# Memory's second load one weight tile sooner, three reorderings on ScalarE and VectorE, and one raw weight pair fetched later

## The chip, the cores and the metric

The kernel runs on the 8 cores of one Trainium2 chip as one program. Each core has a matrix engine (TensorE, PE in the profile, with its weight loads as PEld), VectorE (DVE), ScalarE (ACT), GpSimd (POOL), and SyncE (SP), which here only issues transfers. The time is the device time of the slowest core, in microseconds. Every core reads its inputs and all weights from HBM by itself; the cores don't talk to each other.

## The reference

It is one step of a two-layer streaming encoder over a prompt of 512 tokens and a sample of 64. Cut to what the change touches:

```python
for i in range(DEPTH):                                   # two layers
    hp = rmsnorm(xp, pre_norm[i])
    mk_p, mv_p = project_mem(mem_prompt, mem_norm[i], w_mem_kv[i])   # 256 memory tokens, every layer anew
    q, k, v, qm, z = split_cols(hp @ w_in[i], widths)
    o  = sb_prompt(q, k, v)  if i == 0 else  swa_prompt(q, k, v, bias, sink)
    om = mem_attend(qm, mk_p, mv_p)
    xp = xp + rmsnorm((concat([o, om]) * silu(z)) @ w_out[i], post_norm[i])
```

All matrix products are fp32. The memory tokens are the same in both layers; their norm gain and their weights are not.

## The kernel before

**Who does what.** Cores 0 to 6 each take 64 tokens of the prompt with the keys before them (the branch "prompt"), core 7 takes the sample and the first 64 prompt tokens ("sample"). Both branches come from one function, `emit`, with a `Shape` that holds their tables. What follows is the prompt branch.

**High and low parts.** In the first layer fp32 products are made from two rounded parts. For a weight tile `w` (128 x 1024, 512 KB) ScalarE writes the high part (`split_hi`, line 1237, tile `w_hi`), and GpSimd or VectorE the rest (`split_lo`, lines 710 and 1536, tile `w_lo`); TensorE multiplies high by high, high by low and low by high. Activations are treated the same way: for memory, `mh_hi` comes from ScalarE (`round_mem`, line 1262) and `mh_lo` from VectorE (`mem_rest`, line 1508), eight pieces each; for the tokens it is `round_x` and `rest_x`. Around the end of the first layer (tiles 68 to 87) all low parts are VectorE's.

**The order of the weights.** 88 tiles are loaded through a ring of six slots (`RING`), so tile w's load waits until TensorE is done with tile w-6. Tiles 0 to 7 are memory's first projection, then come values, gates, queries, keys; tiles 64 to 79 are the output projection of the first layer: for output block m, half c. Blocks 0 to 3 have their halves c = 0 in tiles 64 to 67 and c = 1 in 68 to 71; then tiles 72, 73 are block 4, 74, 75 block 5, 76, 77 block 6 and 78, 79 block 7. Tiles 80 to 87 are memory's second projection (`mem_project(1)`): four key tiles, then two pairs of value tiles. The tables count from `T_OUT0` = 64, so an entry 13 is tile 77.

**SyncE's queue** is written out in `sync`. It is strictly in order: a wait holds up all that stands behind. Memory is loaded a second time (`mem_again`), since its place was used in between for the first layer's values; it waits until the last head is done with them (`o_ready`).

**The second layer's weights** aren't split. They come in 27 "raw pairs" of 1 MB (`load_raw`). The first three are loaded during the heads (`early_raw`), the rest follow tile 87, each when its place is free. Pair 3 and 4 are wanted by the second layer's first query product. Behind pair 13 the relative bias (1.15 MB) is read back, which VectorE masks (`mask_bias`, line 1824) before the first window scores.

**ScalarE and VectorE at the end of the first layer.** For each output block m ScalarE copies the sum out of PSUM (`yT`, line 1393), VectorE adds its second part (line 1751), ScalarE squares it (line 1240). Behind block m, ScalarE splits the tiles in `hi_behind[m]`, VectorE those in `lo_behind[m]`. Memory's pieces are rounded by ScalarE behind the square of block 4 (pieces 0 to 3, ahead of that block's tiles) and behind block 5's tiles (4 to 7); VectorE makes `mh_lo` of pieces 0 to 3 behind block 5 and of 4 to 7 behind block 6's tile, by `rest_behind`. TensorE's first tile of the second memory projection wants, in this order: high parts, `w_lo` of tile 80, and at its end `mh_lo` 0 to 7.

**The second layer's order** is a list made by `layer1_order`, walked by all engines. A gate z is multiplied out (`z1`), copied by VectorE (`z_tok`, line 1844), transposed by TensorE (`z1t`), and turned into silu in three steps, `gate1` to `gate3` (VectorE lines 1849, 1852, 1856), with ScalarE's exponentials and logarithm between.

**The start.** ScalarE's queue holds the token rounding (`round_x`), the token squares (`square_x`), whose sum is wanted at the third block of values, and the splits of tiles 6 to 9, in an order written by hand.

## Time and profile before

| | us |
|---|---|
| median of 3 runs | 462.17 |
| lowest and highest | 461.69, 464.72 |
| the profiled execution | 462.77 |
| its span on the slowest core, 4 | 461.2 |
| spans of the prompt's other cores (0, 1, 2, 3, 5, 6) | 454.9, 460.1, 460.6, 457.9, 458.7, 457.8 |
| span of the sample's core, 7 | 445.0 |
| TensorE busy on core 4 | 440.2 |

The profile is one execution, shown for its slowest core unless a row says otherwise; times in it run from the first instruction. Matmuls are pipelined, so "busy" is not "at full rate". The granted clock (PEclk) is a share of 2.4 GHz: 1.00 or 0.50. "[1.16 <-DMA w_in<-weights]" behind a row is the time that its engine stood idle before it, and what ended that. A timeline row with "x4" is four alike, with their time together.

### The profile page before, as it was taken

The page shows a single profiled execution, that of the slowest core. Times are in us where ns is not written, and L with a number is a line of the kernel's source. Part 1 is how long each engine was busy: PE and PEld are TensorE (multiplying, and loading weights), DVE is VectorE, ACT ScalarE, POOL GpSimd, SP SyncE. Part 2 cuts the span into 40 slices and gives each one's busy share as a digit, 9 for nine tenths or more (in the row PEclk, how much of TensorE's full clock was granted, in tenths as well). Part 3 has the DMA queues.
Part 4 walks back from the last instruction along what each step waited for, and adds up shares of the span by engine and source line. Part 5 has one row for each costly group of instructions (what it writes and reads, how often), then busy time and mean ns, then how long its engine had stood idle before and what let it go on. Part 6 is the DMA issues. An engine that isn't in the chain of part 4 may idle for free.

```text
span 461.2 us, 8745 instructions; the slowest of 8 cores (445.0 to 461.2 us)
## 1 busy us (share of the span) xinstructions
PE 440.2 (95%) x3082; PEld 394.9 (86%) x3082; DVE 292.1 (63%) x514; ACT 186.8 (40%) x307; POOL 133.4 (29%) x60
## 2 busy tenths in 40 slices
PE   5989999999999999999999999999997999999993
PEld 3989999997999889999999999999996998665672
DVE  3888511344985778777788777788658751365523
ACT  4775312254142444544454543445565200034311
POOL 0000444497232833566433665330000000000000
PEclk9999999999999999999999999999997999999997
DMA  7997222477022632664433244354894899999921
GB/s 206 284 335 237 94 92 93 142 224 228 2 92 89 224 103 100 204 230 161 147 131 103 105 149 137 104 179 120 295 297 181 253 335 339 339 355 315 318 112 29
DMA packets 28556, 86.27 MB, mean 187 GB/s; under 512 B 5348, under 2 KB 8476, under 8 KB 28252
## 3 DMA queue, kind: packets, MB, share of 16 engines
q1 hardware_dynamic: 24692, 83.95, 55.5%
q10 hardware_dynamic: 3816, 1.70, 1.4%
q8 instruction: 27, 0.44, 0.4%
q14 instruction: 21, 0.17, 0.1%
HBM read 82.18 MB, written 4.64 MB: 188 GB/s over the span
## 4 chain that ended last, share of the span: by engine, by line
PE 73%; DVE 10%; DMA 7%; ACT 4%; issue 3%; SPq 1%; DVEq 0%; ACTq 0%
PE ps L729 72%; DMA w_in<-weights 7%; PE ps L732 2%; DVE prompt_sig L1640 1%; ACT prompt_w_hi L1237 1%; DVE prompt_w_lo L1536 1%; ACT prompt_prob L1455 1%; DVE prompt_carry L1717 1%; DVE prompt_sig L1641 1%; DVE prompt_sb_e L1700 1%; DVE prompt_sp_lo L1713 1%; SPq L587 1%; DVE prompt_bias L1824 1%; DVE prompt_yT L1496 1%; DVE prompt_mh_lo L1508 0%
## 5 line engine op out<-in xcount | busy, mean ns | idle before, releaser
L710 POOL TENSOR_TENSOR prompt_w_lo<-w_in,prompt_w_hi 128x1024 fp32r<-128x1024 f32 x56 | 133.2, 2406 | 178.3 <-ACT prompt_w_hi L1237 99.8
L729 PE MATMUL ps<-prompt_h,prompt_w_hi 128*128 128x384 f32 (+1 forms) x448 | 135.5, 376 | 0.0
L1237 ACT ACTIVATE prompt_w_hi<-w_in 128x1024 fp32r<-128x1024 f32 x87 | 90.0, 1051 | 54.3 <-DMA w_in<-weights 54.2
L729 PE MATMUL ps<-prompt_h,prompt_w_lo 128*128 128x192 f32 (+1 forms) x352 | 102.1, 290 | 0.0
L729 PEld LDWEIGHTS ps<-prompt_h,prompt_w_hi 128*128 128x128 f32 x448 | 83.3, 188 | 7.8
L729 PEld LDWEIGHTS ps<-prompt_h,prompt_w_lo 128*128 128x128 f32 x352 | 66.8, 190 | 4.6
L729 PE MATMUL ps<-prompt_w_hi,prompt_h 128*128 128x256 f32 x384 | 68.9, 281 | 0.7 <-DVE prompt_w_lo L1536 0.7
L729 PEld LDWEIGHTS ps<-prompt_w_hi,prompt_h 128*128 128x128 f32 x384 | 59.3, 188 | 1.3 <-issue 1.3
L729 PE MATMUL ps<-prompt_w_lo,prompt_h 128*128 128x256 f32 x192 | 54.1, 282 | 0.0
L1536 DVE TENSOR_TENSOR prompt_w_lo<-w_in,prompt_w_hi 128x1024 fp32r<-128x1024 f32 x31 | 38.2, 1247 | 11.1 <-ACT prompt_w_hi L1237 10.7
L729 PE MATMUL ps<-prompt_u,prompt_w_hi 128*128 128x384 f32 x128 | 37.1, 362 | 0.3 <-DVE prompt_w_lo L1536 0.3
L729 PEld LDWEIGHTS ps<-prompt_w_lo,prompt_h 128*128 128x128 f32 x192 | 36.1, 188 | 0.0
L729 PE MATMUL ps<-prompt_w,prompt_h 128*64 128x256 f32 (+4 forms) x320 | 35.7, 358 | 0.0
L729 PEld LDWEIGHTS ps<-prompt_w,prompt_h 128*64 128x64 f32 (+1 forms) x320 | 24.2, 142 | 10.1 <-issue 1.8
L729 PE MATMUL ps<-prompt_u,prompt_w_lo 128*128 128x192 f32 x128 | 32.1, 251 | 0.0
L1640 DVE TENSOR_SCALAR prompt_sig<-prompt_sig 128x192 f32<-128x192 f32 x12 | 27.1, 2262 | 6.2 <-ACT prompt_sig L1384 6.2
L1599 DVE TENSOR_SCALAR prompt_sb_v<-ps,prompt_token_rstd 128x256 f32<-128x256 f32 x24 | 11.1, 480 | 29.9 <-PE ps L729 25.0
L1381 ACT ACTIVATE prompt_sb_e<-ps 128x704 f32<-128x704 f32 x12 | 9.1, 761 | 48.6 <-PE ps L729 48.6
L729 PEld LDWEIGHTS ps<-prompt_u,prompt_w_hi 128*128 128x128 f32 x128 | 24.0, 188 | 0.6 <-issue 0.5
L729 PEld LDWEIGHTS ps<-prompt_u,prompt_w_lo 128*128 128x128 f32 x128 | 24.4, 191 | 0.0
L1455 ACT ACTIVATE prompt_prob<-prompt_prob,prompt_stat 128x192 f32<-128x192 f32 x12 | 5.3, 443 | 38.6 <-DVE prompt_stat L1883 38.6
L729 PE MATMUL ps<-prompt_mh_lo,prompt_w_hi 128*128 128x256 f32 x64 | 17.3, 314 | 3.4 <-DVE prompt_mh_lo L1508 3.4
(194 smaller groups left out, 702.3 us busy)
## 6 DMA issues: line engine op xcount, KB each, us to landing
w_in<-weights SPq DMA_DIRECT2D x87, 512.0 KB, 5.1
prompt_w<-weights SPq DMA_DIRECT2D x26, 1024.0 KB, 19.4
prompt_x_tok<-x SPq DMA_DIRECT2D x4, 512.0 KB, 12.3
bias_full<-bias_rows ACTq DMA_DIRECT2D x12, 96.0 KB
prompt_bias<-bias_full SPq DMA_DIRECT2D x1, 1152.0 KB, 21.7
mem_tok<-mem SPq DMA_DIRECT2D x2, 512.0 KB, 5.9
out_mk<-prompt_mem_kT SPq DMA_DIRECT2D x2, 512.0 KB, 14.0
out_mv<-prompt_mem_v SPq DMA_DIRECT2D x2, 512.0 KB, 14.1
```

The lines of the kernel that those rows point to most:

```text
L587: sp.dma_start(x_tok[:, ks, :], a["x"][:, ks, 0:NK]).then_inc(S(f"x_in{q}"), 16)
L710: G.tensor_tensor(w_lo[:, s, :, :], w_in[:, s, :, :], w_hi[:, s, :, :].bitcast(F32), ALU.subtract).then_inc(S("w_lo_done"), 1)
L729: return nc.tensor.matmul(out, lhs, rhs, start=start, stop=True, skip_group_check=True)
L732: return nc.tensor.transpose(out, in_, ident[0:rows, 0:rows])
L1237: A(w_hi[:, w % RING, :, :], w_in[:, w % RING, :, :], ACT.Copy).then_inc(S("w_hi_done"), 1)
L1381: A(e[:, :], flat[:, 0:SB], ACT.Exp).then_inc(S("a_done"), 1)
L1455: A(prob1[:, c % 2, t, 0:KEYS], prob1[:, c % 2, t, 0:KEYS], ACT.Exp, bias=stat[:, s, 1, t:t + 1], accum_out=stat[:, s, 2, t:t + 1])
L1496: return V.scalar_tensor_tensor(out=dst[:, k, :], in0=src[:, k, :], scalar=gains[:, g, l, k:k + 1], in1=r, op0=ALU.mult, op1=ALU.mult)
L1536: V.tensor_tensor(w_lo[:, s, :, :], w_in[:, s, :, :], w_hi[:, s, :, :].bitcast(F32), ALU.subtract).then_inc(S("w_lo_done_v"), 1)
L1599: done(V.tensor_scalar(vtok[:, t, g * 2 * P:(g + 1) * 2 * P], ps[:, bank(name), 0:2 * P], rs_tok[:, t:t + 1], None, ALU.mult), name)
L1640: chain(V.tensor_scalar(sigma, sigma, 1.0, None, ALU.add))
L1641: chain(V.reciprocal(sigma, sigma))
```

## The change

It has five parts.

1. Memory's second load goes from tile 78 to tile 77, and ahead of the wait for that tile's slot instead of behind it. So SyncE issues it right behind tile 76.
2. Raw pair 3 is no longer fetched early, behind tile 82, but behind tile 87, where the others are.
3. On ScalarE tile 79 is split behind the copy and square of block 5, no longer of block 4. On VectorE `mh_lo` 0 and 1 are made behind block 5, and 2 to 7 right behind block 6's addition, ahead of tile 81.
4. In the second layer's list, prompt branch only, `gate3` goes one step on, behind the next step's copies.
5. At the start ScalarE splits tile 7 ahead of the first square, and makes the second square ahead of tiles 8 and 9.

```diff
-            self.early_raw = [T_HEAD + 14, T_HEAD + 18, T_HEAD + 22, T_OUT0 + 18]
+            self.early_raw = [T_HEAD + 14, T_HEAD + 18, T_HEAD + 22]
...
-            self.mem_again = T_OUT0 + 14
+            self.mem_again = T_OUT0 + 13
...
-        self.hi_behind = ((9,), (10,), (11,), (12, 13), (14, 15), (16,), (17, 18), (19,))
+        self.hi_behind = ((9,), (10,), (11,), (12, 13), (14,), (15, 16), (17, 18), (19,))
         self.lo_behind = ((8,), (9,), (10,), (11, 12), (13, 14), (15, 16), (17,), (18,))
-        self.rest_behind = {5: (0, 1, 2, 3), 6: (4, 5, 6, 7)}
...
-    order, scored, last = [], [], len(attention_units(sh)) - 1
+    order, scored, last, held = [], [], len(attention_units(sh)) - 1, None
...
         if not sh.past:
+            order.append(held)
             order += [("n", u) for u in scored if u != last]
...
-        order.append(gates[2])
+        if sh.past:
+            order.append(gates[2])
+        held = gates[2]
...
+            if w == sh.mem_again:
+                if not sh.past:
+
+                    sp.wait_ge(S("o_ready"), SBH)
+                sp.dma_start(mt[:, :, :], a["mem"]).then_inc(S("mem_in"), 16)
             use = last_use(w - sh.ring)
             if use[0] == "half":
                 sp.wait_ge(S("half_used"), use[1] + 1)
             else:
                 projected(sp, use)
-            if w == sh.mem_again:
-                if not sh.past:
-
-                    sp.wait_ge(S("o_ready"), SBH)
-                sp.dma_start(mt[:, :, :], a["mem"]).then_inc(S("mem_in"), 16)
...
         round_x(1)
+        split_hi(7)
         square_x(0)
-        split_hi(7)
         round_x(2)
         round_x(3)
+        square_x(1)
         split_hi(T_V)
         split_hi(T_V + 1)
-        for q in range(1, 4):
+        for q in range(2, 4):
             square_x(q)
...
                 sum_output(m - 1)
+            if m == 6:
+                mem_rest(1, range(2, KT))
             for w in sh.lo_behind[m]:
                 split_lo(T_OUT0 + w)
-            if m in sh.rest_behind:
-                mem_rest(1, sh.rest_behind[m])
+            if m == 5:
+                mem_rest(1, range(2))
```

How the instructions stand now. The line numbers of the changed kernel are three or four higher.

SyncE's queue from the heads' last raw pair on, before: 27 tiles, memory, tiles 78 to 82, raw pair 3, tiles 83 to 87.

```order
L619 DMA prompt_w_2_99<-weights 128x1024
L582 DMA w_in<-weights 128x1024 x27
L636 DMA mem_tok<-mem 128x2048
L582 DMA w_in<-weights 128x1024 x5
L619 DMA prompt_w_3_100<-weights 128x2x1024
L582 DMA w_in<-weights 128x1024 x5
L619 DMA prompt_w_4_101<-weights 128x2x1024
```

The same queue now.

```order
L622 DMA prompt_w_2_99<-weights 128x1024
L585 DMA w_in<-weights 128x1024 x26
L634 DMA mem_tok<-mem 128x2048
L585 DMA w_in<-weights 128x1024 x11
L622 DMA prompt_w_3_100<-weights 128x2x1024
L622 DMA prompt_w_4_101<-weights 128x2x1024
```

Memory moved ahead of tile 77, and raw pair 3 behind tile 87.

ScalarE behind output block 3, before: the copy of block 4, its square, memory's pieces 0 to 3, tiles 78 and 79, block 5, tile 80, pieces 4 to 7.

```order
L1393 ACTIVATE prompt_yT<-ps 128x192
L1240 ACTIVATE prompt_y_sq<-prompt_yT 128x192
L1262 ACTIVATE prompt_mh_hi<-mem_tok,gains 128x256 x4
L1237 ACTIVATE prompt_w_hi<-w_in 128x1024 x2
L1393 ACTIVATE prompt_yT<-ps 128x192
L1240 ACTIVATE prompt_y_sq<-prompt_yT 128x192
L1237 ACTIVATE prompt_w_hi<-w_in 128x1024
L1262 ACTIVATE prompt_mh_hi<-mem_tok,gains 128x256 x4
```

The same place now.

```order
L1397 ACTIVATE prompt_yT<-ps 128x192
L1243 ACTIVATE prompt_y_sq<-prompt_yT 128x192
L1265 ACTIVATE prompt_mh_hi<-mem_tok,gains 128x256 x4
L1240 ACTIVATE prompt_w_hi<-w_in 128x1024
L1397 ACTIVATE prompt_yT<-ps 128x192
L1243 ACTIVATE prompt_y_sq<-prompt_yT 128x192
L1240 ACTIVATE prompt_w_hi<-w_in 128x1024 x2
L1265 ACTIVATE prompt_mh_hi<-mem_tok,gains 128x256 x4
```

Tile 79's split moved behind block 5's copy and square.

VectorE from block 5's addition on (`prompt_rstd` is the running sum of squares), before.

```order
L1751 TENSOR_TENSOR prompt_yT<-ps,prompt_yT 128x192
L1536 TENSOR_TENSOR prompt_w_lo<-w_in,prompt_w_hi 128x1024 x2
L1508 SCALAR_TENSOR_TENSOR prompt_mh_lo<-mem_tok,gains,prompt_mh_hi 128x256 x4
L1481 TENSOR_TENSOR prompt_rstd<-prompt_rstd,prompt_y_sq 128x192
L1751 TENSOR_TENSOR prompt_yT<-ps,prompt_yT 128x192
L1536 TENSOR_TENSOR prompt_w_lo<-w_in,prompt_w_hi 128x1024
L1508 SCALAR_TENSOR_TENSOR prompt_mh_lo<-mem_tok,gains,prompt_mh_hi 128x256 x4
```

The same place now.

```order
L1755 TENSOR_TENSOR prompt_yT<-ps,prompt_yT 128x192
L1540 TENSOR_TENSOR prompt_w_lo<-w_in,prompt_w_hi 128x1024 x2
L1512 SCALAR_TENSOR_TENSOR prompt_mh_lo<-mem_tok,gains,prompt_mh_hi 128x256 x2
L1485 TENSOR_TENSOR prompt_rstd<-prompt_rstd,prompt_y_sq 128x192
L1755 TENSOR_TENSOR prompt_yT<-ps,prompt_yT 128x192
L1512 SCALAR_TENSOR_TENSOR prompt_mh_lo<-mem_tok,gains,prompt_mh_hi 128x256 x6
L1540 TENSOR_TENSOR prompt_w_lo<-w_in,prompt_w_hi 128x1024
```

Two of `mh_lo`'s pieces moved behind block 6's addition, and the last four ahead of tile 81's low part.

## Rows read from the trace of the kernel before

**Rows 1.** The page, busy us of an engine, share of the span, instructions

```profile
PE 440.2 (95%) x3082; PEld 394.9 (86%) x3082; DVE 292.1 (63%) x514; ACT 186.8 (40%) x307; POOL 133.4 (29%) x60
```

**Rows 2.** Spans and granted clock of three cores

```profile
core 0: 454.9 us, clock 0.996
...
core 2: 460.6 us, clock 0.986
...
core 4: 461.2 us, clock 0.986
```

**Rows 3.** Timeline of TensorE, core 4: start, us, instruction, [idle before <-releaser]

```profile
339.36 0.41 PE L729 MATMUL ps<-prompt_u,prompt_w_hi 128*128 128x384 f32 x1 [0.30 <-DVE prompt_w_lo L1536]
...
344.03 0.66 PE L729 MATMUL ps<-prompt_mh_hi,prompt_w_hi 128*128 128x256 f32 x4
...
350.01 1.74 PE L729 MATMUL ps<-prompt_mh_lo,prompt_w_hi 128*128 128x256 f32 x4 [3.43 <-DVE prompt_mh_lo L1508]
```

**Rows 4.** Core 2: timeline of TensorE, and a window as in rows 5

```profile
341.24 0.41 PE L729 MATMUL ps<-prompt_u,prompt_w_hi 128*128 128x384 f32 x1 [1.44 <-DVE prompt_w_lo L1536]
...
342.00:344.00 2.00, 2.00 (x16) 2.00 (x15) 1.62 (x2) 1.94 (x4) 0.00 (x0) 1.00 1.02 297
```

**Rows 5.** Windows, core 4: from:to, us, busy of five engines, PEclk, DMA share, GB/s

```profile
330.00:336.00 6.00, 6.00 (x44) 6.00 (x43) 3.27 (x5) 2.98 (x6) 0.00 (x0) 1.00 0.94 298
...
342.00:348.00 6.00, 4.58 (x36) 4.37 (x34) 3.44 (x7) 3.94 (x8) 0.00 (x0) 1.00 0.94 328
...
350.00:352.00 2.00, 1.99 (x7) 1.67 (x8) 1.76 (x6) 0.00 (x0) 0.00 (x0) 0.50 0.17 59
...
354.00:356.00 2.00, 2.00 (x11) 2.00 (x11) 2.00 (x3) 2.00 (x3) 0.00 (x0) 0.50 0.16 66
...
356.00:358.00 2.00, 2.00 (x19) 2.00 (x18) 1.92 (x3) 0.17 (x1) 0.00 (x0) 1.00 0.00 0
```

**Rows 6.** Timeline of ScalarE, core 4

```profile
330.84 1.06 ACT L1237 ACTIVATE prompt_w_hi<-w_in 128x1024 fp32r<-128x1024 f32 x1 [0.28 <-DMA w_in<-weights]
...
335.22 1.71 ACT L1262 ACTIVATE prompt_mh_hi<-mem_tok,gains 128x256 fp32r<-128x256 f32 x4 [2.01 <-DMA mem_tok<-mem]
...
338.66 1.06 ACT L1237 ACTIVATE prompt_w_hi<-w_in 128x1024 fp32r<-128x1024 f32 x1 [0.78 <-DMA w_in<-weights]
```

**Rows 7.** Timeline of VectorE, core 4

```profile
337.99 1.22 DVE L1536 TENSOR_TENSOR prompt_w_lo<-w_in,prompt_w_hi 128x1024 fp32r<-128x1024 f32 x1 [4.10 <-ACT prompt_w_hi L1237]
...
348.24 1.23 DVE L1536 TENSOR_TENSOR prompt_w_lo<-w_in,prompt_w_hi 128x1024 fp32r<-128x1024 f32 x1 [1.50 <-ACT prompt_w_hi L1237]
...
349.38 1.67 DVE L1508 SCALAR_TENSOR_TENSOR prompt_mh_lo<-mem_tok,gains,prompt_mh_hi 128x256 fp32r<-128x256 f32 x4
```

**Rows 8.** SyncE: memory issued; tile 76 issued; its time to landing

```profile
327.75 0.33 SPq L636 DMA_DIRECT2D mem_tok<-mem  x1
...
L582 SPq DMA_DIRECT2D w_in<-weights x1: 328/328/328, 323.1 to 323.1; - x1
...
DMA to landing us min/median/max: 5.2/5.2/5.2
```

**Rows 9.** The start, core 4: timelines of TensorE and ScalarE

```profile
38.17 0.35 PE L729 MATMUL ps<-prompt_w_hi,prompt_h 128*128 128x256 f32 x1 [0.73 <-DVE prompt_w_lo L1536]
...
34.18 1.07 ACT L1237 ACTIVATE prompt_w_hi<-w_in 128x1024 fp32r<-128x1024 f32 x1 [1.16 <-DMA w_in<-weights]
```

**Rows 10.** Layer 1: timelines of VectorE, TensorE and SyncE, and the page's DMA issues

```profile
401.19 2.55 DVE L1824 TENSOR_TENSOR prompt_bias<-prompt_bias,prompt_key_mask 128x2304 f32<-128x2304 f32 x1
...
415.56 0.42 DVE L1856 TENSOR_TENSOR prompt_silu<-ps,prompt_sig 128x256 f32<-128x256 f32 x1 [2.06 <-ACT prompt_sig L1442]
...
416.57 0.41 PE L732 MATMUL ps<-consts,prompt_z_tok 128*128 128x128 f32 x2 [0.51 <-DVE prompt_z_tok L1844]
...
376.33 2.33 SPq L680 DMA_DIRECT2D prompt_bias<-bias_full  x1
...
prompt_bias<-bias_full SPq DMA_DIRECT2D x1, 1152.0 KB, 21.7
```

More of the change, by code:

```diff
@@ L226, in layer1_order @@
             order.append(gates[1])
-        order.append(gates[2])
+        if sh.past:
+            order.append(gates[2])
+        held = gates[2]
+    assert sh.past or held is None
     order += [("v", u) for u, at in enumerate(sh.when["v"]) if at == len(OWN) - 2]
```

## The prediction

> **What bounds the kernel now.** I read the page first: TensorE is busy in 440.2 of 461.2 us, 95% [rows 1]. There is little idle time to win; what can be won is where TensorE waits, or runs at half clock. Then the cores: the program ends with its slowest, core 4 at 461.2, core 2 at 460.6, and core 0, with the same work, at 454.9 [rows 2]. So 6 us are spent by accident of timing. The timeline of TensorE on core 4 shows where: the last tiles of layer 0's output end and the second memory projection begins at 344.03, runs its high parts, and then stands 3.43 us at 350.01 for `mh_lo`, the low part of memory; the four products behind it take 1.74 us, as each waits for its piece, so the tile ends at 351.6. Core 2 waits for a low weight too, 1.44 us [rows 3, 4]. Then the windows: the granted clock is 0.50 (1.2 GHz) from 350 to 356 and 1.00 (2.4 GHz) before and behind, 11 products in 2 us against 19. TensorE had stood since 346.6 when it fell [rows 3, 5]. ScalarE and VectorE around it show the cause, a chain of handovers: ScalarE waits 2.01 us for `mem_tok` until 335.22, rounds four pieces (1.71), waits again for tile 79 until 338.66 [rows 6]; VectorE waits 4.10 us for tile 78's high part, and starts the last four `mh_lo` only at 349.38, behind tile 81, whose high part it waited for until 348.24 [rows 7].
>
> **The change, part by part.** I count from L, the time at which weight tile 77 lands, since the memory load now stands ahead of it in SP's queue.
>
> *L.* SP issues `mem_tok` at 327.75; in the change it is issued right behind tile 76 at 323.08, since it no longer waits for tile 71's slot (tile 77) or tile 72's (tile 78), and its other wait, for the last head's outputs, is over before TensorE ends output tile 2, for which tile 76 waits itself. Tile 76 lands 5.2 us after issue, at 328.3 [rows 8]. Behind it stand 1.05 MB of memory and 0.52 MB of tile 77. At the 298 GB/s of 330 to 336 [rows 5] they take 5.3 us: L = 333.6. From above L is 335.2, when both had landed before, in the other order [rows 6]. I take 334.0, near the measured rate; before, tile 77 was there at 330.84 (idle 0.28 for it). So the load that helps memory costs this tile 3.2 us.
>
> *ScalarE.* It now waits for tile 77, then no more for memory. From tile 77's split to the end of the square behind it took 2.37 us (330.84 to 335.22 less 2.01) [rows 6]. So: rounding of pieces 0 to 3 from L+2.4 to L+4.1, tile 78 to L+5.1, `yT` 5 copied. Before, tile 79's split (with its wait) stood ahead of that copy; now the copy goes first, VectorE adds, and tiles 79 and 80 are split from L+7.4 to L+9.4, pieces 4 to 7 rounded to L+11.1.
>
> *VectorE.* Low parts (1.22 each [rows 7]): tile 77 at L+3.1, tile 78 at L+6.4, tile 79 at L+9.7, tile 80 at L+11.0; `mh_lo` 0 and 1 by L+11.8, `yT` 6 by L+12.4, and now pieces 2 to 7 at once, six at 0.42 (1.67 for four): L+14.9. Tile 81's split stands behind them instead of ahead; TensorE wants it two tiles later.
>
> *TensorE.* Two groups of output took 339.36 to 344.03, 2.33 each [rows 3]. It wants tile 77 at 336.75 (one group and a 0.30 wait before 339.36), and gets it at 337.1; tile 78 at 340.4 for 339.4, tile 79 at 343.7 for 342.7. So three waits of 0.35, 1.0 and 1.0 us appear where there was one of 0.30. The group ends at 346.1, the high part of memory at 348.5, and the last pieces at L+14.9 decide: the tile ends at L+15.1 = 349.1 instead of 351.6: **-2.5**. What is late next is the low weight tile, not `mh_lo`.
>
> *Clock.* No wait is over 1.1 us, and behind its wait of 1.44 at 341 core 2 shows a granted clock of 1.00 [rows 4]. I expect no half clock. From 351.6 to 356 it cost 4.4 x (1 - 11/19) = 1.9, and 2.5 over the whole 6 us; I take **-2.2**.
>
> *Raw pair 3* goes from behind tile 82 to behind tile 87. 1.05 MB less stand ahead of tiles 83 to 85 (3.5 us at 298 GB/s), which nobody waited for here; price now nothing, hidden by tiles 80 to 82 being split first. It comes back later, as everything of layer 1 stands 3.5 us deeper. The nearest thing is the bias: issued at 376.33, landing 21.7 later at 398.0, wanted by the mask at 401.19 [rows 10], 3.2 us of cover. The queue behind tile 87 starts with TensorE, 4.7 us sooner; so does the want. Cover left: 3.2 - 3.5 = -0.3, and what the mask is late is late for the second unit's probabilities: **+0.4** (0 to 1.5).
>
> *The gate's product* (`gate3`) held to the next step: VectorE stood idle 2.06 us before it for ScalarE, and only then copied `z_tok`, for which TensorE waited 0.51 [rows 10]. The copies' inputs are there, so that wait goes; the transposed probabilities behind it give back 0.1: **-0.4** (0 to -0.5).
>
> *Start.* Tile 7's split ahead of a square brings its low part 1.0 us sooner. But core 4's next wait, 0.73 at 38.17 for tile 9's low part, goes back to tile 8's landing (ScalarE idle 1.16 until 34.18) [rows 9]; the square put ahead of it fills that idle time. Start: **0** on core 4; where tile 8 lands early the square stands in front of it, up to +0.3, and a core limited by the wait for tile 7 gains up to 1.0.
>
> Sum on core 4: 461.2 - 2.5 - 2.2 + 0.4 - 0.4 = 456.5. Core 2, 0.6 us ahead of it, has a wait of 1.44 more for low weights, which stays, and a shorter half clock; I take 3.6 off it: 457.0, and it or another with a late tile is the slowest. With 0.2 for that choice among seven, the span falls by 4.0 to 457.2. This execution took 462.77, so 458.8; the median of the runs shown, 462.17, stands 0.6 below it: **458.2**.
>
> A page speaks to L. The Trainium skill, HBM Reference, Specifications: the two cores of a pair share a stack, about 358 GB/s each. By it, an estimate, memory and tile 77 take 4.4 us behind tile 76, L would be 332.7 and the sum 1.3 lower. The 298 GB/s of the row decide for me.
>
> **The rivals.**
> *The queue is quicker.* 330 to 336 may be slow for this core alone; at the 328 GB/s of 342 to 348 [rows 5], and a queue that never runs dry, L is near 333.1 or less, all three waits shrink with it, and the end comes 1 to 2 us sooner: 456.5. Against it: the layer 1 stream then has no cover left.
> *The waits are spread but the clock still falls* on one core of seven: 2.2 come back, 460.4. For it: three waits within 8 us, then a fourth possible. Against: the row of core 2 above.
> *The layer 1 stream is late*: the 3.5 us cost more than the cover on the core whose bias lands last, by 1.5: 459.7. Nothing else is late with it; the pairs behind are wanted later.
> *Slower*: tile 77 in the queue behind memory. Every us of L is a us of the end. At L = 336.5 the 2.5 are gone; at 339, with the half clock of both stretches, the end is 339 + 15.1 - 351.6 = 2.5 later with nothing saved on the clock and up to 2 us more of it, 466.7. It decides from L = 336.5 with half clock behind it, from 338.7 without. For it: loads land in the order of issue here (tile 77 by 330.84, memory, issued at 327.75, by 335.22, tile 79 by 338.66). The Trainium skill, DMA: Bandwidth & Descriptors, Queues, rings and completion order, says that each engine takes descriptors in ring order; by that rule the tile cannot pass memory, and this trace agrees. Against: both had landed by 335.2 before.
> *Another core rules*, so that core 4's gain shows in part: the other cores have the same waits, and core 0, at 454.9 [rows 2], shows what remains with short ones; I gave 0.2 for it.
>
> **How the numbers follow.** Forecast 0.43 (456.3 to 460.5 of its own: L from 333.6 to 335.2, -0.4 to +1.2, the mask -0.4 to +1.1, the start -1.0); quicker queue 0.15; clock falls 0.23; stream late 0.13; slower 0.06. To leave out no more than 2 in 10 the range goes from 455.2 to 462.3. A measurement of this kernel tells about 1% from no change: 457.5 below, 466.8 above. Faster: most of the quicker queue and the lower part of the forecast, 0.34; slower 0.04; same 0.62.
>
> **What would show it.** ScalarE waits for tile 77 until 333.6 to 335 and not for `mem_tok`; TensorE has waits of about 1 us for `w_lo` at 337 to 343 and none over 1 us for `mh_lo`; the first memory tile ends at 349; the granted clock stays 1.00 from 340 to 400; ahead of `z_tok`'s transposes no wait; the bias lands within 1 us of the mask. Wrong would make it: low weights that make TensorE wait 2 us and more, a clock of 0.50 behind them, or a mask that waits for the bias.

## The result, and the profile after

Over 15 executions each the changed kernel took 460.73 us (median), the kernel before 462.26; the ratio is 0.9962, 95% interval 0.9946 to 0.9979. That is faster by 1.7 us where 4.0 were forecast. The same pair was measured twice more, on other chips: 0.9978 (0.9967 to 0.999) and 0.9953 (0.9936 to 0.9969). All three intervals lie below 1, and say a gain of 1 to 2.2 us. Executions in which a die ran for long at a lowered clock are left out of all ratios.

The page of the changed kernel, which answers to [rows 1], the line of its chain (what ended last, by share of the span), and the spans, which answer to [rows 2]:

```profile
PE 440.0 (95%) x3082; PEld 395.2 (86%) x3082; DVE 289.1 (63%) x514; ACT 186.0 (40%) x307; POOL 133.8 (29%) x60
...
PE 66%; DMA 12%; DVE 9%; SPq 5%; ACT 3%; issue 3%; DVEq 0%; ACTq 0%
```

```profile
core 0: 457.7 us, clock 0.995
...
core 2: 458.0 us, clock 0.993
core 3: 461.4 us, clock 0.988
core 4: 454.3 us, clock 0.996
core 5: 460.1 us, clock 0.993
```

TensorE is as busy as before. Core 4, on which the prediction was summed, ends 6.9 us sooner, and another core, 3, is now as late as core 4 was. Timeline of TensorE around the end of layer 0's output, first core 2, as it looks on most cores, then core 3 with its first products on `mh_lo`; these answer to [rows 3, 4]:

```profile
338.51 0.41 PE L732 MATMUL ps<-prompt_u,prompt_w_hi 128*128 128x384 f32 x1 [0.76 <-DVE prompt_w_lo L1540]
...
341.71 0.41 PE L732 MATMUL ps<-prompt_u,prompt_w_hi 128*128 128x384 f32 x1 [0.69 <-DVE prompt_w_lo L1540]
...
345.31 0.41 PE L732 MATMUL ps<-prompt_u,prompt_w_hi 128*128 128x384 f32 x1 [1.09 <-DVE prompt_w_lo L1540]
```

```profile
341.75 0.66 PE L732 MATMUL ps<-prompt_u,prompt_w_hi 128*128 128x384 f32 x1 [3.05 <-DVE prompt_w_lo L1540]
...
353.28 1.11 PE L732 MATMUL ps<-prompt_mh_lo,prompt_w_hi 128*128 128x256 f32 x8
```

The wait for `mh_lo` is gone on every core, and on cores 0, 1, 2 and 5 three waits for low weights stand before tiles 77, 78 and 79. Cores 4 and 6 have only that for tile 79, and core 3 has a single one of 3.05 us, for tile 77. ScalarE on core 3, for [rows 6], the landing of tile 77, which SyncE issued at 327.3, and VectorE, for [rows 7]:

```profile
338.73 1.06 ACT L1240 ACTIVATE prompt_w_hi<-w_in 128x1024 fp32r<-128x1024 f32 x1 [6.36 <-DMA w_in<-weights]
```

```profile
DMA to landing us min/median/max: 11.3/11.3/11.3
```

```profile
340.11 0.36 DVE L1755 TENSOR_TENSOR prompt_yT<-ps,prompt_yT 128x192 f32<-128x192 f32 x1 [6.14 <-ACT prompt_yT L1397]
...
351.10 2.46 DVE L1512 SCALAR_TENSOR_TENSOR prompt_mh_lo<-mem_tok,gains,prompt_mh_hi 128x256 fp32r<-128x256 f32 x6
```

The tile lands at 338.6, and with it block 4's copy, its sum, and the next two splits are late. The windows of core 3, for [rows 5]:

```profile
330.00:336.00 6.00, 6.00 (x45) 6.00 (x44) 3.26 (x6) 1.81 (x4) 0.00 (x0) 1.00 0.96 268
...
340.00:342.00 2.00, 0.25 (x1) 0.28 (x2) 1.49 (x2) 1.45 (x5) 0.00 (x0) 0.68 0.94 330
342.00:344.00 2.00, 2.00 (x9) 2.00 (x8) 0.43 (x1) 1.68 (x4) 0.00 (x0) 0.50 0.49 199
344.00:346.00 2.00, 2.00 (x10) 2.00 (x9) 1.42 (x3) 0.25 (x1) 0.00 (x0) 0.50 0.02 8
```

Behind the long wait the granted clock is 0.50 (1.2 GHz), 9 and 10 products in 2 us. The half clock was not done away with everywhere: on this core it only came 8 us sooner, with the wait. On the other six cores none follows, where the kernel before had it behind the wait for `mh_lo` on six of seven (all but core 0). In layer 1, core 3's mask and the transposes, for [rows 10]:

```profile
402.20 2.56 DVE L1830 TENSOR_TENSOR prompt_bias<-prompt_bias,prompt_key_mask 128x2304 f32<-128x2304 f32 x1 [0.27 <-DMA prompt_bias<-bias_full]
```

```profile
417.14 0.41 PE L735 MATMUL ps<-consts,prompt_z_tok 128*128 128x128 f32 x2 [0.43 <-DVE prompt_silu L1862]
```

The mask waits for the bias, as the forecast had it. The wait of 0.51 for `z_tok` is gone on the other six cores.

### The profile page after: what moved, and what is told of

It reads as the page before. It is cut to its first block, busy times and chain, and to the rows that moved or that the text cites. A ratio compares the mean times of both kernels' runs of the same rounds, so it can differ in the third digit from the quotient of the medians.

```text
span 461.4 us, 8744 instructions; the slowest of 8 cores (443.9 to 461.4 us)
## 1 busy us (share of the span) xinstructions
PE 440.0 (95%) x3082; PEld 395.2 (86%) x3082; DVE 289.1 (63%) x514; ACT 186.0 (40%) x307; POOL 133.8 (29%) x60
## 4 chain that ended last, share of the span: by engine, by line
PE 66%; DMA 12%; DVE 9%; SPq 5%; ACT 3%; issue 3%; DVEq 0%; ACTq 0%
PE ps L732 65%; DMA prompt_bias<-bias_full 5%; SPq L622 5%; DMA prompt_x_tok<-x 3%; DMA w_in<-weights 2%; DMA mem_tok<-mem 2%; PE ps L735 1%; DVE prompt_sig L1644 1%; DVE prompt_w_lo L1540 1%; ACT prompt_prob L1459 1%; DVE prompt_carry L1721 1%; ACT prompt_h L1279 1%; DVE prompt_sig L1645 1%; DVE prompt_sb_e L1704 1%; DVE prompt_sp_lo L1717 1%
## 5 line engine op out<-in xcount | busy, mean ns | idle before, releaser
L732 PE MATMUL ps<-prompt_h,prompt_w_lo 128*128 128x192 f32 (+1 forms) x352 | 102.1, 290 | 0.0
L732 PE MATMUL ps<-prompt_u,prompt_w_hi 128*128 128x384 f32 x128 | 39.8, 380 | 3.0 <-DVE prompt_w_lo L1540 3.0
L732 PE MATMUL ps<-prompt_u,prompt_w_lo 128*128 128x192 f32 x128 | 33.2, 260 | 0.0
L732 PEld LDWEIGHTS ps<-prompt_w,prompt_h 128*64 128x64 f32 (+1 forms) x320 | 24.2, 142 | 10.1 <-issue 1.8
L732 PEld LDWEIGHTS ps<-prompt_u,prompt_w_hi 128*128 128x128 f32 x128 | 25.6, 200 | 3.3 <-issue 3.3
L732 PEld LDWEIGHTS ps<-prompt_u,prompt_w_lo 128*128 128x128 f32 x128 | 26.0, 203 | 0.0
L732 PE MATMUL ps<-prompt_w_hi,prompt_mh_hi 128*128 128x256 f32 x64 | 18.2, 285 | 2.0 <-DVE prompt_w_lo L1540 2.0
## 6 DMA issues: line engine op xcount, KB each, us to landing
out_mv<-prompt_mem_v SPq DMA_DIRECT2D x2, 512.0 KB, 13.9
```

The source lines that it names most:

```text
L732: return nc.tensor.matmul(out, lhs, rhs, start=start, stop=True, skip_group_check=True)
```

## The experiments

Each kernel ran in five rounds against the kernel before, on the same chip; intervals are 95%. So that cores that start up to 3 us apart can be compared, I read two lengths on cores 0 to 6 of every profile and took their means: the **stage**, from the start of the last product with `carry_lo` (last head) to the start of the last `mh_lo` product of the first memory tile, and the **rest**, from there to the last product. "Tile 77" and "memory" are their landings, counted from the stage's start. (The expectation of `mem_only` counts the stage to the end of that product, some 0.3 us later.)

| kernel | memory's load | VectorE | ScalarE | tile 77 | memory | stage | ratio |
|---|---|---|---|---|---|---|---|
| before | old | old | old | 21.1 | 24.6 | 39.7 | 1 |
| mem_only | new | old | old | 24.4 | 22.6 | 41.1 | 1.0031 |
| u_order | new | old | old | 24.1 | 22.5 | 40.8 | 1.0033 |
| vec_only | old | new | old | 20.5 | 24.7 | 37.0 | 0.9925 |
| hi_old | old | new | old | 20.9 | 24.9 | 37.1 | 0.9913 |
| a_hi_old | new | new | old | 24.3 | 22.9 | 38.3 | 0.9931 |
| order_only | old | new | new | 21.0 | 25.0 | 38.0 | 0.9940 |
| u_memraw | old | new | new | 20.8 | 25.0 | 38.3 | 0.9934 |
| u_mem | old | new | new | 21.4 | 25.0 | 38.2 | 0.9954 |
| changed | new | new | new | 24.3 | 22.9 | 39.4 | 0.9962 |
| again | new | new | new | 24.3 | 23.0 | 39.4 | 0.9978 |
| changed3 | new | new | new | 24.2 | 22.8 | 39.3 | 0.9953 |

The stage goes by the three columns: memory's earlier load +1.2, VectorE's order -2.7, ScalarE's order +1.1; 39.7 + 1.2 - 2.7 + 1.1 = 39.3. ScalarE's new order was never run without VectorE's. In the runs that touch only another part the stage stays within 0.2 of its partner's: `raw_only` 39.8, `u_raw` 39.6, `u_gate` 39.2, `u_start` 39.5.

Why the load costs 1.2 can be read off the same profiles, core by core. Where memory stands ahead of tile 77, the stage ends a fixed time behind tile 77's landing: 16.7 us on all seven cores of `mem_only` and `u_order`, 15.1 in the changed kernel (15.5 on core 3 of its first profile, with 6.8 us of half clock in the stage), 13.9 in `a_hi_old`. Where memory stands behind tile 77, the stage goes with memory's landing instead: 13.0 to 13.2 us behind it on all seven cores of `order_only`, 14.6 to 16.1 in the kernel before. So memory's landing did matter before. But moving the load only changed which of the two lands last, tile 77 at 24.3 instead of memory at 24.6, and the work behind tile 77 is longer (with the new order 15.1 us for 13.0). In the changed kernel both halves of the new order together cut that work from 16.7 to 15.1, which is what stood behind memory before, and the stage is nearly where it was.

The runs follow in the order in which they were made.

**The changed kernel once more.** 

> The changed kernel once more, beside the three that undo one part each, so that all are read against the same executions of the kernel before. Measured so far: 0.9962 of the kernel before, some 1.7 us, for a forecast of 4.0. Theory Queue: on the core that ends last, tile 77 lands late behind memory (before: 330.8; in the profile of the changed kernel 338.6 on core 3, 332.1 to 337.4 on the others), and the waits for low weights give back what memory's earlier end brought. Theory Bias: the raw pair that was moved back makes the bias land with the mask (402.1 against 402.2 on core 3), which gives back some 1 us. Theory Start: the new order of splits and squares at the start costs up to 1 us. All three expect 0.994 to 0.998 here, and the slowest core of the profile again with tile 77 landing after 336 (Queue), or its mask waiting for the bias (Bias).

Measured: 0.9978 (0.9967 to 0.999). Core 0 was slowest, with the largest wait for tile 77, and half clock with it again (3.4 us, from 340.4):

```profile
339.89 0.41 PE L732 MATMUL ps<-prompt_u,prompt_w_hi 128*128 128x384 f32 x1 [1.95 <-DVE prompt_w_lo L1540]
```

```profile
342.00:344.00 2.00, 2.00 (x9) 2.00 (x9) 1.56 (x3) 0.10 (x1) 0.00 (x0) 0.55 0.28 113
```

And on three cores the late bias was felt further on. VectorE, then TensorE, on core 4:

```profile
400.18 2.56 DVE L1830 TENSOR_TENSOR prompt_bias<-prompt_bias,prompt_key_mask 128x2304 f32<-128x2304 f32 x1 [0.64 <-DMA prompt_bias<-bias_full]
...
414.56 0.42 DVE L1862 TENSOR_TENSOR prompt_silu<-ps,prompt_sig 128x256 f32<-128x256 f32 x1 [1.40 <-ACT prompt_sig L1446]
```

```profile
415.13 0.41 PE L735 MATMUL ps<-consts,prompt_z_tok 128*128 128x128 f32 x2 [0.80 <-DVE prompt_silu L1862]
```

Both Queue and Bias show.

**Memory's load put back.**

```diff
-            self.mem_again = T_OUT0 + 13
+            self.mem_again = T_OUT0 + 14
...
-            if w == sh.mem_again:
-                if not sh.past:
-                    sp.wait_ge(S("o_ready"), SBH)
-                sp.dma_start(mt[:, :, :], a["mem"]).then_inc(S("mem_in"), 16)
             use = last_use(w - sh.ring)
...
+            if w == sh.mem_again:
+                if not sh.past:
+                    sp.wait_ge(S("o_ready"), SBH)
+                sp.dma_start(mt[:, :, :], a["mem"]).then_inc(S("mem_in"), 16)
```

> The changed kernel with memory's second load back at its place before: issued behind tile 77, behind its slot's wait, ahead of tile 78's load. The rounding of memory and the order of the splits stay new. The prediction's step (memory sooner is worth 2.5 and the half clock 2.2) expects this kernel 3 to 4.5 us slower than the changed one, about the time of the kernel before. Theory Queue: what the earlier load gives in memory it takes at tile 77, so the two are within 1 us, or this one is faster by up to 2; tile 77 lands 3 us sooner in its row, the waits for low weights before 342 shrink to one of 0.3, and waits for mh_lo come back near 350. Theories Bias and Start expect nothing of their own here.

Measured: 0.9954 (0.994 to 0.9968), so faster than the changed kernel beside it by 0.0024 (1.1 us; the intervals just touch), where the prediction's step would have it slower. The stage is 38.2 for 39.4. No wait for `mh_lo` came back, against what Queue expected; TensorE on core 3 has two waits for low weights, and none ahead of them:

```profile
338.81 0.41 PE L732 MATMUL ps<-prompt_u,prompt_w_hi 128*128 128x384 f32 x1 [0.46 <-DVE prompt_w_lo L1540]
...
342.42 0.41 PE L732 MATMUL ps<-prompt_u,prompt_w_hi 128*128 128x384 f32 x1 [1.10 <-DVE prompt_w_lo L1540]
```

So memory need not come sooner at all once the order is new.

**Raw pair 3 early again.**

```diff
-            self.early_raw = [T_HEAD + 14, T_HEAD + 18, T_HEAD + 22]
+            self.early_raw = [T_HEAD + 14, T_HEAD + 18, T_HEAD + 22, T_OUT0 + 18]
```

> The changed kernel with the fourth raw pair of layer 1 fetched early again, behind tile 82. The prediction put +0.4 on this part (0 to 1.5), so this kernel 0.4 us faster than the changed one; theory Bias expects 0.8 to 1.5 us faster, with the bias landing 3 us or more ahead of the mask on the slowest core; theories Queue and Start expect no difference, or slower by up to 0.5, as tiles 83 to 85 then land later behind the pair.

Measured: 0.9961 (0.9948 to 0.9973), 0.8 us faster than the changed kernel beside it, though the intervals overlap a little. The rest is 100.5 on all seven cores, against a mean of 101.15 with up to 102.1 in `again`, and the bias lands 2.2 us or more ahead of the mask on every core, where in `again` the mask waits for it on three, by 0.6 to 1.1 us. Core 3's mask, which no longer waits:

```profile
399.04 2.55 DVE L1830 TENSOR_TENSOR prompt_bias<-prompt_bias,prompt_key_mask 128x2304 f32<-128x2304 f32 x1
```

**The start as before.**

```diff
+        square_x(0)
         split_hi(7)
-        square_x(0)
         round_x(2)
         round_x(3)
-        square_x(1)
```

(and the loop of squares from 1 again). 

> The changed kernel with the start's order of splits and squares as before. The prediction's step has 0 (0.3 loss to 1.0 gain) for this part; theory Start expects this kernel 0.5 to 1.0 us faster than the changed one, with TensorE's waits for low weights 7, 8 and 9 shorter in sum; theories Queue and Bias expect no difference.

Measured: 0.9977 (0.9963 to 0.999), the changed kernel's own 0.9978. Theory Start falls, and the 0 holds to within the interval of 0.6 us. The stage's own start says the same: over the kernels of one chip it is at 310.2 with the new start (`u_order`, `u_memraw`, `hi_old`, `mem_later`, `u_gate`) and 310.3 with the old one (`mem_only`, `order_only`, `raw_only`).

**Both queue parts undone.** 

> The changed kernel with both queue parts undone: memory's second load behind tile 77 and the fourth raw pair behind tile 82, as in the kernel before. What stays of the change is the order of splits, squares and roundings, the gate's product and the start. Undone singly they gave 0.9954 (memory) and 0.9961 (raw pair) where the changed kernel gave 0.9978. Theory Order (the gain is all in the order of the roundings, and both queue parts cost): 0.993 to 0.995, 1.5 to 2 us faster than the changed kernel, no waits for mh_lo near 350, no waits for silu near 415, the bias 3 us or more ahead of the mask. Rival Overlap (the two lose the same microsecond, since both make the stream of layer 1 late): 0.995 to 0.996, no better than one undone alone. The prediction's steps (memory sooner worth 2.5) expect it 2 us or more slower than the changed kernel, 1.002.

Measured: 0.9934 (0.9913 to 0.9955). The stage is 38.3. What is left of the change gains 3 us, against the 1 to 2 of the whole. "Order" holds, and 1.002 is out.

**The old order under the new load.** 

> The changed kernel with the order of splits and roundings in layer 0's output as before (tile 79 split ahead of block 5's copy; pieces 0 to 3 rounded behind tile 79's low part, 4 to 7 behind tile 81's); memory still loads ahead of tile 77. Theory Order: the waits for mh_lo near 350 come back (2 to 3.5 us, as in the kernel before), and those for low weights near 338 to 342 stay, so it is slower than the changed kernel by 1.5 to 3 us, 1.001 to 1.004 of the kernel before. The prediction's step took the gain of 2.5 as made by load and order together; if it were made by the earlier load alone, this kernel would equal the changed one, 0.998.

Its edit is the reverse of part 3. Measured: 1.0033 (1.0013 to 1.0054), slower than the kernel before. TensorE on core 4 pays twice, for the tile that stands behind memory and for `mh_lo`:

```profile
339.36 0.41 PE L732 MATMUL ps<-prompt_u,prompt_w_hi 128*128 128x384 f32 x1 [2.36 <-DVE prompt_w_lo L1540]
...
351.75 1.74 PE L732 MATMUL ps<-prompt_mh_lo,prompt_w_hi 128*128 128x256 f32 x4 [2.00 <-DVE prompt_mh_lo L1512]
```

VectorE shows the last links of the chain; this is the stretch of [rows 7]:

```profile
349.98 1.23 DVE L1540 TENSOR_TENSOR prompt_w_lo<-w_in,prompt_w_hi 128x1024 fp32r<-128x1024 f32 x1 [1.51 <-ACT prompt_w_hi L1240]
351.12 1.67 DVE L1512 SCALAR_TENSOR_TENSOR prompt_mh_lo<-mem_tok,gains,prompt_mh_hi 128x256 fp32r<-128x256 f32 x4
```

The last pieces wait for tile 81's split, which waits for ScalarE, which waits for block 6's sum. These links are set by the order of the instructions, and moving the transfer leaves them as they are; what it changes is the landing from which they count.

**The new order alone,** part 3 put into the kernel before. 

> The kernel before with only the new order of splits and roundings in layer 0's output; both loads, the gate's product and the start as before. Theory Order: this part alone gives the whole gain or more, 0.994 to 0.997, TensorE's wait for mh_lo near 350 gone, with one or two waits of about 1 us for low weights of tiles 78 and 79 in its place. If the order needs the earlier load (the prediction had VectorE round pieces 2 to 7 only when memory had landed 2 us sooner), it gives nothing, 1.000, and waits for mh_lo of 1 to 2 us stay.

Measured: 0.994 (0.9918 to 0.9962), the wait for `mh_lo` gone, memory landing at 25.0 as before. The order did not need the load; the stage is 38.0.

**The gate's product back.** 

> The changed kernel with the gate's product back in its own step, ahead of the copies of z_tok. The prediction put -0.4 on this part (0 to -0.5): this kernel 0.4 us slower than the changed one, 0.9987, with the wait of 0.5 for z_tok near 415 back on every core. Rival: the wait for silu of 0.8 to 1.2 us, seen on the cores whose bias lands late, is made by the product being held; then this kernel is faster by up to 0.8 on those cores, and has no wait for silu.

Measured: 0.9973 (0.9946 to 1.0). The wait for `z_tok` is back on four of seven cores (0.28 to 0.52 us), and the time can't be told from the changed kernel's. No core waits for silu, but neither does one of `changed3`, so this says nothing on the rival. One core can be compared: core 6 ran its rest at a granted clock of 1.00 up to 452 here, with the wait of 0.52, and its rest took 100.9, for 100.5 to 100.6 in the three profiles of the changed kernel. So the part is worth some 0.3 us, by one profile of one core.

**The load alone.** 

> The kernel before with only memory's second load moved: behind tile 76, ahead of the slot wait and of tile 77. I read a stage on seven cores: from TensorE's last wait for carry_lo near 309 to the end of the first memory tile. Its mean was 40.0 us in the kernel before, 39.6 in the changed one, 38.5 in it with the load put back, 38.3 in the kernel before with the new order alone, 41.05 in the changed one with the old order. Theory Order (load costs, order gains): the load alone lengthens the stage by about 1 us, to 41, and the kernel is 1.001 to 1.004 of the kernel before. The prediction's step (the earlier load makes memory's low part earlier): the stage shrinks to 38, ratio 0.995.

Part 1's edit in the kernel before. Measured: 1.0031 (1.0008 to 1.0053), stage 41.1. TensorE on core 3:

```profile
338.58 0.41 PE L729 MATMUL ps<-prompt_u,prompt_w_hi 128*128 128x384 f32 x1 [1.10 <-DVE prompt_w_lo L1536]
...
350.97 1.74 PE L729 MATMUL ps<-prompt_mh_lo,prompt_w_hi 128*128 128x256 f32 x4 [2.00 <-DVE prompt_mh_lo L1508]
```

**The raw pair alone.** 

> The kernel before with only the fourth raw pair moved behind tile 87. From the end of the first memory tile to the last product the seven cores took 102.7 us in the changed kernel's second profile with the waits for silu near 415, 102.0 to 102.4 without them; the raw pair alone should bring the bias's landing to within 0 to 3 us of the mask, and where it is last a wait of 0.5 to 1.3 us for z_tok or silu beyond the 0.5 of the kernel before. Theory: slower by 0.3 to 1.0 us, 1.001 to 1.002. Rival: without the earlier load the queue has enough cover, and this costs nothing, 1.000.

Part 2's edit in the kernel before. Measured: 0.9999 (0.9981 to 1.0017). The rival holds here: the bias landed 1.3 us or more ahead of the mask on every core, and the part costs nothing that can be measured. But this chip slowed TensorE behind the stage (last section), which may have given the queue time, so it isn't shown that the part is free on the others. What it costs hangs on how late the bias is. On the chip of `again` the mean rest is 0.6 us longer than in `u_raw`, and that of `u_mem`, which also fetches the pair late, 0.8. In the first profile of the changed kernel (100.6) and in `changed3` (102.7, for 102.9 in `vec_only` on that chip) nothing shows.

**One half of the new order.** This kernel is `u_memraw`, with ScalarE's half undone as well:

```diff
-        self.hi_behind = ((9,), (10,), (11,), (12, 13), (14,), (15, 16), (17, 18), (19,))
+        self.hi_behind = ((9,), (10,), (11,), (12, 13), (14, 15), (16,), (17, 18), (19,))
```

> The kernel with both queue parts undone (0.9934) and of the two halves of the new order only one: tile 79's high part again ahead of block 5's copy, while VectorE still rounds memory's pieces 2 to 7 right behind block 6's add. If the gain is VectorE's order alone: 0.993 to 0.995, the wait for mh_lo gone. If tile 79's split has to move too, because its wait on ScalarE holds back block 5's copy and with it everything on VectorE: 0.996 to 0.999, a wait for mh_lo of 1 us or more near 350, and the wait of 1.1 for tile 79's low weight gone.

Measured: 0.9913 (0.9892 to 0.9933), 4.0 us under the kernel before, the lowest ratio of all, though it can't be told from `vec_only` below. Core 4, with its longest stage, has a single wait, for tile 78:

```profile
341.11 0.41 PE L732 MATMUL ps<-prompt_u,prompt_w_hi 128*128 128x384 f32 x1 [1.20 <-DVE prompt_w_lo L1540]
```

The wait of 1.09 for tile 79 in the changed kernel comes of its new order: ScalarE in `u_memraw`, core 3, stands for block 5's sum and only then splits tile 79.

```profile
340.75 0.37 ACT L1243 ACTIVATE prompt_y_sq<-prompt_yT 128x192 f32<-128x192 f32 x1 [2.08 <-DVE prompt_yT L1755]
341.02 1.99 ACT L1240 ACTIVATE prompt_w_hi<-w_in 128x1024 fp32r<-128x1024 f32 x2
```

**Memory later still.** Shown against `u_memraw`:

```diff
-            self.mem_again = T_OUT0 + 14
+            self.mem_again = T_OUT0 + 15
...
-            if m == 4:
-                round_mem(1, range(0, KT // 2))
             for w in sh.hi_behind[m]:
                 split_hi(T_OUT0 + w)
+            if m == 4:
+                round_mem(1, range(0, KT // 2))
```

> The kernel with both queue parts undone (0.9934), and memory's load one place later still: behind tile 78, whose split now stands ahead of the rounding of pieces 0 to 3. Theory Slack (memory is wanted at 346 and can land as late as 337; each tile ahead of it comes 1.5 to 3 us sooner): TensorE's waits of 0.7 to 1.3 us for tile 78's low weight near 340 go, that of 1.1 for tile 79 stays, the stage from the last head to the first memory tile takes 37.5 to 38.0 instead of 38.5, and the kernel is 0.991 to 0.993. Rival: the rounding now ends a block later, block 5's copy is late, and a wait for mh_lo of 1 us comes back: 0.994 to 0.997.

Measured: 0.995 (0.9931 to 0.9969), stage 38.3 on the mean, from 36.4 to 40.2, so no gain over `u_memraw`. Slack held for tile 78, whose wait is gone, and failed for tile 79: the wait before it grew to 2.2 us on core 3, with half clock behind it. A wait for `mh_lo`, as the rival had it, did not come.

```profile
344.47 0.41 PE L732 MATMUL ps<-prompt_u,prompt_w_hi 128*128 128x384 f32 x1 [2.21 <-DVE prompt_w_lo L1540]
```

**Three on one chip,** to take the chip out of the comparison. 

> The changed kernel on the chip of the runs that follow, so that all three stand against the same executions of the kernel before. It gave 0.9962 and 0.9978. Expected 0.996 to 0.998, the stage from the last head to the first memory tile 39.4, as in its two profiles, waits for low weights of 0.4 to 1.4, 0.7 and 1.1 us before tiles 77, 78 and 79. If instead most of the difference to the kernels with the loads put back (0.9934, 0.9913) came from the chip they ran on, this one gives 0.993 or less here.

Measured: 0.9953 (0.9936 to 0.9969), with the same stage and the same waits.

> The kernel before with VectorE's half of the new order alone: memory's pieces 2 to 7 rounded right behind block 6's add, ahead of tile 81's low part, pieces 0 and 1 behind block 5. ScalarE's order, both loads, gate and start as before. Theory VectorE (the wait for mh_lo came of tile 81's split standing ahead of the last pieces and of nothing else): 0.991 to 0.9935, stage 37.0 to 37.5 (37.1 with the gate's and the start's parts beside it), no wait for mh_lo, and none of 1.1 us for tile 79's low weight. If the gate's product and the start carried part of the 0.9913: 0.994 to 0.996.

Its edit is VectorE's half of part 3, in the kernel before. Measured: 0.9925 (0.9909 to 0.9942), stage 37.0: half of one part gives more than all five together. The two intervals overlap slightly, as both hang on the same executions of the kernel before; the kernels' own six executions each are 460.3 to 462.4 us against 462.3 to 463.7. VectorE and TensorE on core 5:

```profile
343.82 0.88 DVE L1507 SCALAR_TENSOR_TENSOR prompt_mh_lo<-mem_tok,gains,prompt_mh_hi 128x256 fp32r<-128x256 f32 x2
...
345.48 2.46 DVE L1507 SCALAR_TENSOR_TENSOR prompt_mh_lo<-mem_tok,gains,prompt_mh_hi 128x256 fp32r<-128x256 f32 x6
347.85 1.22 DVE L1535 TENSOR_TENSOR prompt_w_lo<-w_in,prompt_w_hi 128x1024 fp32r<-128x1024 f32 x1
```

```profile
340.20 0.41 PE L728 MATMUL ps<-prompt_u,prompt_w_hi 128*128 128x384 f32 x1 [0.87 <-DVE prompt_w_lo L1535]
```

> The changed kernel with tile 79's high part again split ahead of block 5's copy; memory still loads ahead of tile 77, and the raw pair stands behind tile 87. With the loads as before this took 1.0 us off (0.9934 to 0.9913; stage 38.3 to 37.1), since tile 79's low part then doesn't wait for block 5's square. Theory Two costs (the earlier load costs 1.2, ScalarE's new order 1.0, each by itself): 0.994 to 0.996, stage 38.2 to 38.5, waits for tiles 77 and 78 there, that of 1.1 for tile 79 gone. Rival (the new order of ScalarE was right for the earlier load, because tile 79 lands 3 us later): no gain or a loss against the changed kernel, 0.997 or more, with a wait for tile 79's low part, or for mh_lo.

Measured: 0.9931 (0.9915 to 0.9947), stage 38.3, waits of 1.41 and 0.69 on core 1 and none for tile 79. "Two costs" holds: ScalarE's half costs 1.1 under the new load too.

## Why the prediction came out wrong

The direction was right and the size was not: 1.7 us instead of 4.0. By its own steps:

**"L"** was put at 334.0 on core 4, 24.0 from the stage's start at 310.0. The mean of seven cores is 24.3, and the tile's delay behind memory is 3.2 us (21.1 to 24.3), as forecast. What was missed is the spread: 22.6 to 26.7 in one execution. Memory and tile 77 landed 6.1 us behind tile 76 on the mean (18.2 to 24.3), for 5.3 at 298 GB/s; that is 258 GB/s. The Trainium skill, HBM Reference, Specifications, with 358 GB/s per core, would give 4.4 us, an estimate, and is further off than the row. And tile 77 landed behind memory on every core. The Trainium skill, DMA: Bandwidth & Descriptors, Queues, rings and completion order, has each DMA engine take descriptors in ring order, but says that a later one may finish its write first, so "by that rule the tile cannot pass memory" claims more than the page. In the traces it did not pass in any run. "Every us of L is a us of the end" held exactly: the 15.1 us behind tile 77 are the same on six of seven cores, so its spread went into the end.

**"TensorE waits 0.35, 1.0 and 1.0"**: 0.76, 0.69, 1.09 on core 2; right in kind, and in sum 0.2 off. **"The first memory tile ends at L+15.1"**: the last product starts there, so its end is 0.4 later.

**"-2.5"** is the term that failed. Its size was core 4's own. That core's stage was 41.2, the longest of seven (38.2 to 41.2, mean 39.7), and a new stage of 38.7 was taken from it. The new mean is 39.4: 1.5 of the 2.5 came from the choice of the core, 0.7 from the new stage, and 0.3 was there. And its parts were not told apart. The prediction spoke of "the load that helps memory" and counted everything from L, so load and order had one price. The rows that it quoted, the last four `mh_lo` behind tile 81's split [rows 7], name the order, and the runs separate them: VectorE's order alone is worth -2.7, the load +1.2, ScalarE's half +1.1.

**"-2.2" for the clock** was right for core 4, whose rest went from 102.7 to 100.6, and it is most of what was gained at all: on the means of the seven cores in the two profiles, the stage gave 0.3 and the rest 1.3 (101.9 to 100.6). In the kernel before six cores had half clock behind the wait for `mh_lo`, and rests of 101.6 to 102.7. Core 0 had none, and its rest was 100.7, with the wait of 0.50 for `z_tok` in it. Here are core 0 and core 1 of the kernel before:

```profile
352.00:354.00 2.00, 2.00 (x19) 2.00 (x18) 2.00 (x3) 1.49 (x2) 0.00 (x0) 1.00 0.97 348
```

```profile
352.00:354.00 2.00, 2.00 (x12) 2.00 (x11) 1.83 (x4) 1.70 (x3) 0.00 (x0) 0.55 0.03 12
```

So some 1.2 of the 1.3 is clock, and what the wait for `z_tok` gave back is partly taken by a wait for a low weight near 365 that grew from 0.46 to 0.7. The clock's part comes of VectorE's order too: in `mem_only`, `u_order` and `raw_only`, with the old one, six, five and four cores have half clock behind the wait for `mh_lo`; with the new one no kernel has that wait. But one core of seven, then another, had half clock at 341 instead of 350. Two of the rivals are what happened on core 3: "the waits are spread but the clock still falls", at 0.23, and the slower side, tile 77 behind memory deciding "from L = 336.5". L was 338.6 there, its stage 42.2.

**"With 0.2 for that choice among seven"** is where the miss shows in the total. Core 4 itself ended 6.9 us sooner, more than its sum said, as its tile 77 landed first of all; the time is that of another core. The kernel before already held the core to ask about. Core 1, its wait for `mh_lo`, and the start of its stage against core 4's:

```profile
core 1: 460.1 us, clock 0.988
```

```profile
311.79 0.33 PE L729 MATMUL ps<-prompt_carry_lo,prompt_minus_ones 128*128 128x384 f32 x1
...
350.30 1.74 PE L729 MATMUL ps<-prompt_mh_lo,prompt_w_hi 128*128 128x256 f32 x4 [2.29 <-DVE prompt_mh_lo L1508]
```

```profile
310.03 0.34 PE L729 MATMUL ps<-prompt_carry_lo,prompt_minus_ones 128*128 128x384 f32 x1
```

It begins the stage 1.8 us behind core 4. With the forecast's 38.7, a rest of 100.6 and 7.0 behind it, core 1 ends at 458.1, not 457.0; with the measured 39.4, at 458.8. That alone turns -4.0 into -2.4. The remaining 0.2 to 1.4 of the three measurements is a core whose tile 77 lands late, or whose mask waits. Over the twelve executions of the first measurement that its ratio rests on, cores 3 and 4 were slowest three times each, cores 1 and 2 twice, 0 and 5 once: there is no one slowest core to sum on.

**Raw pair +0.4**: nothing alone on its chip, 0 to 0.6 in the changed kernel's profiles, 0.8 between two times. The cover of -0.3 was a wait of 0.27 for the bias on core 3, and 0.6 to 1.1 on three cores of `again`. **Gate -0.4**: the wait of 0.5 went; its worth is some 0.3 by one core, and is not resolved in the time. **Start 0**: held.

## What to carry to other kernels

Take the chain of an engine that hands over late back link by link, and price what comes from the order of instructions apart from what comes from a landing: here six roundings put ahead of one split were worth more than the whole change, and the load with which they were priced cost time. Where several cores do the same work, price a change on the mean of their stages and then take the latest start, not on the core that was slowest once. A load that is moved ahead in a strict queue delays what it passes, here by 3.2 us in every profile. It gains nothing where what it passes is wanted as urgently, even if its own landing was the last thing waited for before. To see which landing decides, subtract it from the stage's end on every core: the one that leaves the same number on all of them is the one.

## What was not expected of the hardware

On the two chips of the runs from `u_memraw` on, every profile shows stretches at a granted clock of 0.81, between the two levels: up to 16 us long, one that starts between 353 and 366 and one between 383 and 395, on cores 0 to 5 and at nearly the same time on both cores of a pair. The kernel before has no profile there, but took 465 to 466 us on these chips, for 462 to 463. The stretches cost time: in `changed3` the rest took 103.6 us on core 5, which had two of 15.2, and 100.5 on core 6, which had none there. Core 4 of `hi_old` made 48 products in 6 us in one, against 53 in a window at 1.00 before it. On the cores that have the first stretch in `changed3`, the wait of 0.7 for a low weight near 365 is gone, while core 6 keeps it; that the other engines don't slow down along with TensorE would explain it, but is not shown.

```profile
350.00:356.00 6.00, 6.00 (x53) 6.00 (x52) 5.58 (x9) 4.71 (x6) 0.00 (x0) 1.00 0.71 231
358.00:364.00 6.00, 6.00 (x48) 6.00 (x47) 5.81 (x11) 2.65 (x3) 0.00 (x0) 0.81 1.00 296
```

TensorE had not stood still in the 6 us before the stretch, so this is not the half clock that comes with a long wait; no run here shows what sets it off.
